# Recurrent gates of a two-block kernel: fp32 matmuls replaced by three passes over high and low parts

## The chip, the cores and the metric

The kernel runs on one core of a Trainium2 chip. The metric is the device time of one execution in microseconds. Before the change it is 2959.23 us, the median of three runs (2958.3 to 2960.57).

## The reference, cut to what matters

Two transformer-like blocks run one after the other on a sequence of 1024 positions with 1024 channels, all in fp32. The change is in the recurrent branch of the second block. For each of 8 groups of 128 channels, with z the projected input:

```python
u = centred_depthwise_conv(u, conv_w, conv_b)      # out[t] = bias + sum_j u[t-2+j] * w[j], j = 0..3, zeros outside
# rg_lru, for each of two directions:
r_gate = sigmoid(block_diag_linear(u, w_a, b_a))
i_gate = sigmoid(block_diag_linear(u, w_i, b_i))
log_a = -8 * r_gate * softplus(-lam)
a = exp(log_a)
bx = sqrt(max(-expm1(2 * log_a), 0)) * (i_gate * u)
h = linear recurrence h[t] = a[t] * h[t-1] + bx[t]  # forwards, or backwards
y_rec = ((h_fwd + h_bwd) * gelu(y_branch)) @ w_rec_o
```

The input of the convolution is `z @ w_in + b_in`, so the input bias stands in front of the taps.

## The kernel before, in words

Activations are stored with channels on the 128 partitions and the 1024 positions along the free axis. A full projection of 128 output channels is a "job" (`job`, L625 to L643): for 8 blocks of input channels, TensorE multiplies high weights by high input, high weights by low input, and low weights by high input, each in two halves of 512 columns, in the fp32r type. A job is thus 48 matmuls of 128x512. It goes into one of two double banks of PSUM, `PJ[0]` and `PJ[1]`. GpSimd (`split`, L499 to L513) makes the high and low weights of each job from the raw weights: a one-column operation (L507), the high part (L508), the low part (L513). It starts on the weights of a job when the job two earlier is done. VectorE takes the product out of PSUM with `take` (L1751 to L1754), which multiplies by the reciprocal of the norm, and so frees the bank.

The recurrent stage has 8 blocks of channels m = 0 to 7 (`rec_round`, L1003 to L1028). Each block has four jobs and the gates: with q = 2m + the first round, TensorE does job (q,0), the input of the convolution; job (q,1), the gelu branch; then the gates; then job (q+1,0) and job (q+1,1), the two output gates, whose results go to DRAM. Block 0 does job (q+1,0) ahead of the gates. The gates are four products (direction d, gate g) of a 128x128 block-diagonal weight by the convolution's result `RU`, in fp32, two halves each, into the other half of PSUM, `PX`: gate g has columns 1024g to 1024g+1023. Each waits for ScalarE to have read the same PSUM columns of the direction before (L1020, semaphore `r_sig`), and increments `r_gates`.

VectorE's order for block m (`rec_block`, L2272 to L2301) is: take of the gelu branch into T[0] (L2275), both input gates times `RU` (L2278), the low part of the last block's output (L2270), two squares for the root (L2284), take of job (q+1,0) into the scratch `RC` (L2285; the profile calls it RU after its name string), per direction a product and a scan (L2288, L2290), the sum (L2294), times gelu (L2296), take of job (q+1,1) into `RC` (L2299), and then the convolution of block m+1 (`rec_conv`, L2251 to L2266). That last part first waits until the DMA that stores `RC` to DRAM has landed (L2255), takes job (q,0) of the next block, adds the input bias (L2258), and applies tap 2 with the convolution's bias (L2263) and taps 0, 1 and 3 (L2266, all into T[1], which the code calls `RU` and the profile TT). The last one increments `r_conv`, which TensorE awaits (L1014).

ScalarE (`rec_gates`, L1576 to L1603) applies the sigmoid to each gate (L1585, L1587), writes the high part of the last block's output (L1574), and does the tanh, exponentials, root and gelu. SyncE (L449 to L473) issues the weight loads, the loads of the gate weights `WG` (two buffers, by the block's parity) and the stores of `RC`. Its queue is in order, so each wait in it holds what is behind it.

In the loops each VectorE instruction that is wrapped in a `Tally` is followed by a wait for its own completion; where the next one has an operand whose address depends on the loop's counter, that address is computed in between.

## Time and profile before

| | |
|---|---|
| Median of three runs | 2959.23 us |
| The profiled execution, its own time | 2958.95 us |
| Its span, first to last instruction | 2957.1 us |
| TensorE busy | 2900.3 us, 98% of the span |
| TensorE weight loads | 2328.4 us, 79% |
| VectorE busy | 1875.0 us, 63% |
| GpSimd busy | 1274.2 us, 43% |
| ScalarE busy | 1024.3 us, 35% |
| Mean granted TensorE clock | 0.998 of full speed |
| Recurrent stage, first gates of block 0 to the last block's output | 1475 to 1858 us of the span |
| Fp32 gate matmuls (L1022) | 128 records, 56.4 us in that stretch |

The span is the time from the first to the last instruction of the profiled execution; the execution's own time is 1.85 us longer. Busy shares are over the whole span. The recurrent stage is 13% of it.

### The profile page before, as it was taken

Reading aid. Unit: us, or ns where it says so; the run is one execution under the profiler, and the core shown is the slowest. Engines: PE = TensorE matmul, PEld = TensorE weight load, DVE = VectorE, ACT = ScalarE, POOL = GpSimd, SP = SyncE. Lnnn points to the kernel's source line nnn. Section 1 sums busy time; section 2 is a strip of 40 time slices with the busy share of each in tenths; the row PEclk is TensorE's granted clock in tenths of the full one; section 3 lists DMA queues with packets and bytes.
Section 4 is the critical chain, followed back from the end, with each engine's and each line's share of the span. In section 5 each row is a group of like instructions: output and inputs, shape, how many; then the busy total and the mean of one; then the engine's idle time right before and its main releaser. Section 6 shows DMA issues by size and latency. Waiting matters only on the chain.

```text
span 2957.1 us, 37163 instructions
## 1 busy us (share of the span) xinstructions
PE 2900.3 (98%) x13952; PEld 2328.4 (79%) x13952; DVE 1875.0 (63%) x1863; ACT 1024.3 (35%) x1419; POOL 1274.2 (43%) x1043
## 2 busy tenths in 40 slices
PE   9999999989999999999999999999999999999998
PEld 7887778866878888888777777888688788888886
DVE  7998764444575787776565656221675867777764
ACT  4116751033343332223253435112732534233321
POOL 0003323321364777763333332332433647777760
PEclk9999999999999999999999999999999999999999
DMA  3131021220133423232312121421431234232231
GB/s 143 50 75 49 2 100 43 78 79 22 36 110 101 154 96 107 98 107 85 114 61 79 60 75 60 164 105 50 181 142 44 82 101 144 98 124 100 100 114 57
DMA packets 77839, 265.27 MB, mean 90 GB/s; under 512 B 7552, under 2 KB 8064, under 8 KB 74368
## 3 DMA queue, kind: packets, MB, share of 16 engines
q1 hardware_dynamic: 57552, 183.89, 18.7%
q10 hardware_dynamic: 20144, 79.44, 7.4%
q8 instruction: 94, 1.54, 0.2%
q14 instruction: 49, 0.40, 0.0%
HBM read 208.25 MB, written 52.95 MB: 88 GB/s over the span
## 4 chain that ended last, share of the span: by engine, by line
PE 82%; DVE 8%; ACT 4%; DMA 3%; issue 1%; POOL 1%; ACTq 0%; DVEq 0%; SPq 0%; POOLq 0%
PE psum L640 50%; PE psum L923 15%; PE psum L974 3%; PE psum L1137 3%; PE psum L1022 2%; DMA raw<-weights 2%; PE psum L745 1%; DMA hid<-TT 1%; PE psum L761 1%; PE psum L775 1%; PE psum L889 1%; DVE SX L2058 1%; PE psum L1066 1%; PE psum L1075 1%; PE psum L1088 1%
## 5 line engine op out<-in xcount | busy, mean ns | idle before, releaser
L640 PE MATMUL psum<-A_hi,w_hi 128*128 128x512 f32 x1536 | 478.8, 393 | 2.4 <-POOL w_lo L519 1.2
L640 PE MATMUL psum<-A_lo,w_hi 128*128 128x512 f32 x1536 | 473.3, 389 | 0.0
L640 PE MATMUL psum<-A_hi,w_lo 128*128 128x512 f32 x1536 | 472.9, 389 | 0.0
L507 POOL TENSOR_TENSOR small<-par 128x1 f32<-128x1 f32 x149 | 39.8, 267 | 1003.2 <-PE psum L640 841.2
L640 PEld LDWEIGHTS psum<-A_hi,w_hi 128*128 128x128 f32 x1536 | 287.1, 188 | 69.0 <-issue 6.9
L513 POOL TENSOR_TENSOR w_lo<-raw,w_hi 128x1024 fp32r<-128x1024 f32 (+1 forms) x133 | 331.8, 2495 | 11.1
L640 PEld LDWEIGHTS psum<-A_hi,w_lo 128*128 128x128 f32 x1536 | 288.4, 188 | 60.2
L640 PEld LDWEIGHTS psum<-A_lo,w_hi 128*128 128x128 f32 x1536 | 288.4, 188 | 60.2
L640 PE MATMUL psum<-B_hi,w_hi 128*128 128x512 f32 x832 | 258.0, 391 | 1.1 <-DVE B_lo L2270 1.1
L640 PE MATMUL psum<-B_hi,w_lo 128*128 128x512 f32 x832 | 256.2, 389 | 0.0
L640 PE MATMUL psum<-B_lo,w_hi 128*128 128x512 f32 x768 | 236.5, 389 | 0.0
L923 PE MATMUL psum<-XS,w_hi 128*128 128x512 f32 x768 | 236.3, 389 | 0.0
L923 PE MATMUL psum<-XS,W 128*128 128x512 f32 x864 | 211.8, 389 | 0.5 <-POOL w_lo L591 0.5
L923 PEld LDWEIGHTS psum<-XS,W 128*128 128x128 f32 x864 | 161.9, 188 | 34.9 <-POOL w_lo L591 1.3
L531 POOL TENSOR_SCALAR P<-P,small 128x704 f32<-128x704 f32 x64 | 54.2, 860 | 313.3 <-DVE small L1887 313.3
L640 PEld LDWEIGHTS psum<-B_hi,w_hi 128*128 128x128 f32 x832 | 155.9, 188 | 35.5 <-issue 1.6
L640 PEld LDWEIGHTS psum<-B_hi,w_lo 128*128 128x128 f32 x832 | 156.2, 188 | 32.6
L640 PEld LDWEIGHTS psum<-B_lo,w_hi 128*128 128x128 f32 x768 | 144.2, 188 | 30.0
L923 PEld LDWEIGHTS psum<-XS,w_hi 128*128 128x128 f32 x768 | 144.2, 188 | 29.9
L1436 ACT ACTIVATE XS<-XSF 128x1024 fp32r<-128x1024 f32 x84 | 89.3, 1063 | 224.9 <-PE psum L923 100.8
L974 PE MATMUL psum<-SX,WX_hi 128*128 128x512 f32 x512 | 158.4, 391 | 7.1 <-DVE SX L2058 7.1
L508 POOL TENSOR_SCALAR w_hi<-raw 128x1024 fp32r<-128x1024 f32 (+1 forms) x149 | 152.7, 1025 | 0.0
(348 smaller groups left out, 5439.6 us busy)
## 6 DMA issues: line engine op xcount, KB each, us to landing
raw<-weights SPq DMA_DIRECT2D x256, 512.0 KB, 3.7
hid<-TT ACTq DMA_DIRECT2D x60, 512.0 KB, 2.7
XSF<-hid SPq DMA_DIRECT2D x48, 512.0 KB, 5.3
BM<-rel_bias ACTq DMA_DIRECT2D x8, 1152.0 KB, 8.7
gate_spill<-RU SPq DMA_DIRECT2D x16, 512.0 KB, 3.2
ULF<-hid SPq DMA_DIRECT2D x6, 1024.0 KB, 7.0
x_spill<-H ACTq DMA_DIRECT2D x1, 4096.0 KB, 11.8
R<-gate_spill ACTq DMA_DIRECT2D x8, 512.0 KB, 4.6
```

What stands on the lines that cost most here:

```text
L507: pool.tensor_tensor(small[:, 12:13], par[:, 0:1], par[:, 0:1], ALU.mult)
L508: hi = pool.tensor_scalar(w_hi[:, s, 0:kb], raw[:, s, 0:kb], 1.0, 1.0, ALU.mult, ALU.mult)
L513: pool.tensor_tensor(w_lo[:, s, 0:kb], raw[:, s, 0:kb], f32(w_hi[:, s, 0:kb]), ALU.subtract).then_inc(S["w_split"], 1)
L531: pool.tensor_scalar(probs, probs, rsums[p % 3][:, h:h + 1], 1.0, ALU.mult, ALU.mult).then_inc(S["probs"], 1)
L640: last = pe.matmul(PJ[s][:, c:c + step], w[:, s, k, :], b[:, k, c:c + step], start=(k == 0 and i == 0), stop=(k == kblocks - 1 and i == 2))
L745: last = pe.matmul(pair_bank(p, h)[:, at_key:at_key + n], Q[rows, m, query:query + P], moving, start=True, stop=True)
L761: last = pe.transpose(turned_to(h, side)[:, P * k:P * k + P], P1[h][p % 3][:, key:key + P], ident[:])
L923: last = pe.matmul(bank, w[a][:, at_w + i, :], XS[layer][:, x, b, i, :], start=(i == 0 and t == 0), stop=(i == 1 and t == 2))
L974: last = pe.matmul(bank, WX[a][:, slot, k, :], moving[b][:, k, :], start=(k == 0 and i == 0), stop=(k == 3 and i == 2))
L1022: last = pe.matmul(PX[:, 1024 * g + HALF * h:1024 * g + HALF * h + HALF], WG[slot][:, 2 * d + g, :], RU[:, HALF * h:HALF * h + HALF], star ...
L1137: last = pe.matmul(fin_bank(n), w, x[:, k, half_of(h)], start=(k == 0 and i == 0), stop=(k == KB - 1 and i == 2))
L1436: tallies["st_hi"](act.activation(x[:, i, 0], xf[:, i, 1], ACT.Copy))
```

## The change

TensorE now does each gate as three fp32r passes: high weight by high input, low weight by high input, high weight by low input. In direction 0 both gates' first two passes come first, then a new wait for the low input (`r_low`), then the two third passes. In direction 1 the three passes of a gate stand together. GpSimd splits the gate weights once per block (`gate_split`), behind the weight splits of round q and ahead of those of round q+1. The gate weights have one buffer, and the low part is written over the raw weights; SyncE loads the next block's only when this block's four gates are done, and this wait stands ahead of the two weight loads of the next block's round q. VectorE no longer adds the input bias as an operation: it is folded into constants (`edge`), made once, with corrections for the first two columns and the last. The last tap is computed twice, once into the high part `RUH` (the type rounds it) and once into `RU`, and the low part `RUL` is their difference. `RUH` lies in Z[1]'s memory, `RUL` in that of `RC`.

```diff
@@ memory @@
-        WG = [at(f"WG{i}", o_h + KIB4 * 7 + 2048 * i, [4, P]) for i in range(2)]
+        WG = at("WG", o_h + KIB4 * 7, [4, P])
+        WGH, WGL = at("WGH", o_h + KIB4 * 7 + 2048, [4, P], F32R), at("WGL", o_h + KIB4 * 7, [4, P], F32R)
+        RUL, RUH = at("RUL", o_h, [SEQ], F32R), at("RUH", o_h + KIB4 * 6, [SEQ], F32R)
@@ SyncE @@
                 if m == 0:
                     sp.wait_ge(S["spilled"], 16)
-                    for slot in range(2):
-                        load_gates(slot, slot)
+                    load_gates(0)
+                    sp.wait_ge(S["r_gates"], 4)
+                    load_gates(1)
             with sp.Fori(1, 4) as i:
                 for par_ in range(2):
                     m = 2 * i + par_
-                    sp.wait_ge(S["r_gates"], 4 * m - 4)
-                    load_gates(m, par_)
+                    sp.wait_ge(S["r_gates"], 4 * m)
+                    load_gates(m)
@@ GpSimd @@
-            splits(ROUNDS["rec_in"], ROUNDS["qkv2"] + 6)
+            def gate_split(m):
+                pool.wait_ge(S["wg"], 16 * m + 16)
+                if not (isinstance(m, int) and m == 0):
+                    pool.wait_ge(S["r_gates"], 4 * m)
+                pool.tensor_tensor(small[:, 12:13], par[:, 0:1], par[:, 0:1], ALU.mult)
+                chain(pool.tensor_scalar(WGH[:], WG[:], 1.0, 1.0, ALU.mult, ALU.mult))
+                pool.tensor_tensor(WGL[:], WG[:], f32(WGH[:]), ALU.subtract).then_inc(S["wg_split"], 1)
+            for s in range(2):
+                split(ROUNDS["rec_in"], s)
+            for s in range(2):
+                split(ROUNDS["rec_in"] + 1, s)
+            gate_split(0)
+            with loop(pool, 1, KB, {chain: 5}) as m:
+                for s in range(2):
+                    split(2 * m + ROUNDS["rec_in"], s)
+                gate_split(m)
+                for s in range(2):
+                    split(2 * m + (ROUNDS["rec_in"] + 1), s)
+            splits(ROUNDS["rec_out"], ROUNDS["qkv2"] + 6)
@@ TensorE, rec_round @@
-                pe.wait_ge(S[f"wg{slot}"], (m // 2 + 1) * 16 if isinstance(m, int) else wg_value)
+                pe.wait_ge(S["wg_split"], m + 1)
+                def gate(d, g, w, x, start, stop):
+                    for h in range(2):
+                        last = pe.matmul(PX[:, 1024 * g + HALF * h:1024 * g + HALF * h + HALF], w[:, 2 * d + g, :],
+                                         x[:, half_of(h)], start=start, stop=stop)
+                    return last
                 for d in range(2):
                     for g in range(2):
                         if d or not first:
                             pe.wait_ge(S["r_sig"], 4 * m + (2 * d + g - 1))
-                        for h in range(2):
-                            last = pe.matmul(PX[:, 1024 * g + HALF * h:1024 * g + HALF * h + HALF],
-                                             WG[slot][:, 2 * d + g, :], RU[:, HALF * h:HALF * h + HALF],
-                                             start=True, stop=True)
-                        last.then_inc(S["r_gates"], 1)
+                        gate(d, g, WGH, RUH, True, False)
+                        gate(d, g, WGL, RUH, False, False)
+                        if d:
+                            gate(d, g, WGH, RUL, False, True).then_inc(S["r_gates"], 1)
+                    if d == 0:
+                        pe.wait_ge(S["r_low"], m + 1)
+                        for g in range(2):
+                            gate(d, g, WGH, RUL, False, True).then_inc(S["r_gates"], 1)
@@ VectorE, once, before lam_ready @@
+            bias, own = (par[:, at:at + KB] for at in (PARAMS["b_in"] + B_U, PARAMS["rec_conv_b"]))
+            taps = [par[:, PARAMS["rec_conv_w"] + KB * j:PARAMS["rec_conv_w"] + KB * j + KB] for j in range(REC_TAPS)]
+            for n, j, sign in ((0, 1, -1.0), (1, 0, -1.0), (2, 3, -1.0), (3, 2, 1.0)):
+                chain(dve.scalar_tensor_tensor(edge[:, n, :], taps[j], sign, bias, ALU.mult, ALU.mult))
+            chain(dve.tensor_tensor(edge[:, 0, :], edge[:, 0, :], edge[:, 1, :], ALU.add))
+            chain(dve.tensor_tensor(edge[:, 3, :], edge[:, 3, :], own, ALU.add))
+            for n in (0, 2):
+                chain(dve.tensor_tensor(edge[:, 3, :], edge[:, 3, :], edge[:, n, :], ALU.subtract))
@@ VectorE, rec_conv @@
-                chain(dve.tensor_scalar(RC[:], RC[:], pcol("b_in", m + B_U), None, ALU.add))
-                for j in (2, 0, 1, 3):
-...
+                raw_taps, at_m = RC, slice(m, m + 1) if isinstance(m, int) else bass.ds(m, 1)
+                w = [pcol("rec_conv_w", m + KB * j) for j in range(REC_TAPS)]
+                chain(dve.tensor_scalar(RU[:], raw_taps[:], w[2], edge[:, 3, at_m], ALU.mult, ALU.add))
+                chain(dve.scalar_tensor_tensor(RU[:, 1:SEQ], raw_taps[:, 0:SEQ - 1], w[1], RU[:, 1:SEQ], ALU.mult, ALU.add))
+                chain(dve.scalar_tensor_tensor(RU[:, 0:SEQ - 1], raw_taps[:, 1:SEQ], w[3], RU[:, 0:SEQ - 1], ALU.mult, ALU.add))
+                chain(dve.tensor_tensor(RU[:, SEQ - 1:SEQ], RU[:, SEQ - 1:SEQ], edge[:, 2, at_m], ALU.add))
+                first_two = lambda t: t[:, 0:2].rearrange("p (a b) -> p a b", b=1)
+                chain(dve.tensor_tensor(first_two(RUH), first_two(RU), edge[:, 0:2, at_m], ALU.add))
+                last_tap = raw_taps[:, 0:SEQ - 2], w[0], RU[:, 2:SEQ]
+                tl["r_conv"](dve.scalar_tensor_tensor(RUH[:, 2:SEQ], *last_tap, ALU.mult, ALU.add))
+                chain(dve.tensor_tensor(first_two(RU), first_two(RU), edge[:, 0:2, at_m], ALU.add))
+                chain(dve.scalar_tensor_tensor(RU[:, 2:SEQ], *last_tap, ALU.mult, ALU.add))
+                tl["r_low"](dve.tensor_tensor(RUL[:], RU[:], f32(RUH[:]), ALU.subtract))
```

## Rows read from the trace of the kernel before

**Rows 1.** The page, chain that ended last: shares of the span by engine

```profile
PE 82%; DVE 8%; ACT 4%; DMA 3%; issue 1%; POOL 1%; ACTq 0%; DVEq 0%; SPq 0%; POOLq 0%
```

**Rows 2.** Busy time by stretch, one block (stretch, length, busy and count, clock, DMA share, GB/s)

```profile
1667.30:1717.70 50.40, 50.40 (x210) 39.08 (x209) 30.73 (x20) 21.05 (x19) 16.99 (x12) 1.00 0.20 68
```

**Rows 3.** The chain in order of time, two pieces of one block (start us, us, what)

```profile
1717.83 6.87 PE psum L1022 x16
1724.70 43.53 PE psum L640 x192
```

**Rows 4.** Timeline, PE and ACT during the gates (start us, us, engine, line, idle before)

```profile
1717.67 7.03 PE L1022 MATMUL psum<-TT,WG 128*128 128x512 f32 x16
1719.69 1.11 ACT L1585 ACTIVATE R<-psum,par 128x1024 f32<-128x1024 f32 x1 [23.12 <-PE psum L1022]
1724.83 1.11 ACT L1587 ACTIVATE I<-psum,par 128x1024 f32<-128x1024 f32 x1 [0.60 <-PE psum L1022]
```

**Rows 5.** Timeline, PE weight loads during the gates

```profile
1717.44 0.41 PEld L1022 LDWEIGHTS psum<-TT,WG 128*128 128x128 f32 x2
1720.86 0.43 PEld L1022 LDWEIGHTS psum<-TT,WG 128*128 128x128 f32 x2 [0.42 <-ACT R L1585]
```

**Rows 6.** Timeline, DVE in the second half of a block, up to the next gates

```profile
1747.08 3.17 DVE L2290 TENSOR_TENSOR_SCAN Z<-R,I 128x1024 f32<-128x1024 f32 x1
1750.28 3.23 DVE L2294 TENSOR_TENSOR Z<-Z,Z 128x1024 f32<-128x1024 f32 x1
1753.64 1.22 DVE L2296 TENSOR_TENSOR Z<-Z,acc 128x1024 f32<-128x1024 f32 x1
1755.09 1.22 DVE L1754 TENSOR_TENSOR RU<-psum,rstd 128x1024 f32<-128x1024 f32 x1 [0.23 <-DVE Z L2296]
1759.80 1.22 DVE L1754 TENSOR_TENSOR RU<-psum,rstd 128x1024 f32<-128x1024 f32 x1 [3.48 <-DMA gate_spill<-RU]
1761.17 0.75 DVE L2258 TENSOR_SCALAR RU<-RU,par 128x1024 f32<-128x1024 f32 x1
1762.12 0.82 DVE L2263 TENSOR_SCALAR TT<-RU,par 128x1024 f32<-128x1024 f32 x1 [0.20 <-DVE RU L2258]
1763.09 1.28 DVE L2266 SCALAR_TENSOR_TENSOR TT<-RU,par,TT 128x1022 f32<-128x1022 f32 x1 [0.15 <-DVE TT L2263]
1764.53 2.71 DVE L2266 SCALAR_TENSOR_TENSOR TT<-RU,par,TT 128x1023 f32<-128x1023 f32 x2 [0.15 <-DVE TT L2266]
```

**Rows 7.** Timeline, POOL in the same stretch

```profile
1747.06 1.05 POOL L508 TENSOR_SCALAR w_hi<-raw 128x1024 fp32r<-128x1024 f32 x1
1748.19 4.24 POOL L513 TENSOR_TENSOR w_lo<-raw,w_hi 128x1024 fp32r<-128x1024 f32 x1
...
1758.72 2.40 POOL L513 TENSOR_TENSOR w_lo<-raw,w_hi 128x1024 fp32r<-128x1024 f32 x1
1768.38 0.19 POOL L507 TENSOR_TENSOR small<-par 128x1 f32<-128x1 f32 x1 [7.26 <-PE psum L640]
1768.53 1.04 POOL L508 TENSOR_SCALAR w_hi<-raw 128x1024 fp32r<-128x1024 f32 x1
```

**Rows 8.** Groups by form, POOL's splits at 512 columns (busy us, mean ns)

```profile
L513 POOL TENSOR_TENSOR w_lo<-raw,w_hi 128x512 fp32r<-128x512 f32 x8 | 11.1, 1392 | 0.7
L508 POOL TENSOR_SCALAR w_hi<-raw 128x512 fp32r<-128x512 f32 x8 | 4.9, 617 | 0.0
```

**Rows 9.** Timeline, DVE where the small constants are made

```profile
556.73 0.18 DVE L2008 TENSOR_SCALAR small<-LAM 128x16 f32<-128x16 f32 x1
558.66 1.23 DVE L1754 TENSOR_TENSOR XQ<-psum,rstd 128x1024 f32<-128x1024 f32 x1 [1.76 <-PE psum L640]
```

**Rows 10.** Block 0: timeline of DVE and PE, and from the page the weight loads' landing

```profile
1488.47 1.23 DVE L2284 SCALAR_TENSOR_TENSOR Z<-t,Z 128x1024 f32<-128x1024 f32 x1 [2.43 <-ACT t L1597]
1493.68 0.70 PE L640 MATMUL psum<-A_hi,w_hi 128*128 128x512 f32 x2 [0.48 <-DVE RU L1754]
raw<-weights SPq DMA_DIRECT2D x256, 512.0 KB, 3.7
```

More of the change, by code:

```diff
@@ L224, in build @@
         XPT = [at(f"XPT{i}", o_a + 32768 + 8192 * i, [2, SEQ]) for i in range(2)]
-        LAM = at("LAM", o + 1536, [4, 16])
+        LAM, edge = at("LAM", o + 1536, [4, 16]), at("edge", o + 1792, [4, KB])
         RU, RC = T[1], at("RU", o_h, [SEQ])
@@ L269, in build @@
                  "u_hi u_sq u_lo st_hi st_sum st_lo st_weights st_done st_read hid0 hid1 hx_a hx_b hx_c hx_d sx_in us_split pair_sums pair_hi us_done us_copied us_read us_left us_right spilled std_out std_in "
-                 "wg0 wg1 r_conv r_scan r_gates r_sig r_z r_sq r_root r_y r_out r_hi r_lo "
+                 "wg wg_split r_conv r_low r_scan r_gates r_sig r_z r_sq r_root r_y r_out r_hi r_lo "
                  "g_sig g_out0 g_out1 g_in0 g_in1 mixed_out0 mixed_out1 mixed_in gates_in att_sum split_hi split_lo x_back2 "
@@ L1000, in _, with rec_round @@
             mlp("ff", A, B, 2, 0)
-            def rec_round(m, slot, first=False):
+            def rec_round(m, first=False):
                 q = 2 * m + ROUNDS["rec_in"]
@@ L1028, in rec_round @@
                 job(q + 1, 1, A)
-            rec_round(0, 0, first=True)
-            rec_round(1, 1)
-            with pe.Fori(1, 4) as i:
-                wg_value = 16 * i + 16
-                rec_round(2 * i, 0)
-                rec_round(2 * i + 1, 1)
+            rec_round(0, first=True)
+            with pe.Fori(1, KB) as m:
+                rec_round(m)
             rounds("rec_out", 4, B, ready=(S["r_lo"], [k + 1 for k in range(KB)]))
@@ L1746, in _ @@
             ones = ("glu_first fin_acc norm_lo norm_acc rope_made masked attended ln_sum ln_centred ln_added ln_scaled ln_lo "
-                    "std_made m_made x_max x_probs x_lo u_lo st_sum st_lo st_weights st_read us_read us_left us_right r_conv r_scan r_sq r_out r_lo att_sum split_lo "
+                    "std_made m_made x_max x_probs x_lo u_lo st_sum st_lo st_weights st_read us_read us_left us_right r_conv r_low r_scan r_sq r_out r_lo att_sum split_lo "
                     "y_ready lam_ready").split()
@@ L2257, in rec_conv @@
                 dve.wait_ge(free[0], q + 1)
-                chain(dve.tensor_scalar(RC[:], RC[:], pcol("b_in", m + B_U), None, ALU.add))
-                for j in (2, 0, 1, 3):
-                    w = pcol("rec_conv_w", m + KB * j)
-                    a, b = max(0, 2 - j), min(SEQ, SEQ + 2 - j)
-                    if j == 2:
-                        chain(dve.tensor_scalar(RU[:], RC[:], w, pcol("rec_conv_b", m), ALU.mult, ALU.add))
-                    else:
-                        done = tl["r_conv"] if j == 3 else chain
-                        done(dve.scalar_tensor_tensor(RU[:, a:b], RC[:, a + j - 2:b + j - 2], w, RU[:, a:b], ALU.mult, ALU.add))
+                raw_taps, at_m = RC, slice(m, m + 1) if isinstance(m, int) else bass.ds(m, 1)
[11 more added lines that the diff above has]
+                tl["r_low"](dve.tensor_tensor(RUL[:], RU[:], f32(RUH[:]), ALU.subtract))
             def rec_out_lo(m):
@@ L2304, in _ @@
             rec_block(0, first=True)
-            rec_per = {chain: 2 + 3 + 4, tl["r_conv"]: 1, tl["r_sq"]: 2, tl["r_scan"]: 2, tl["r_out"]: 1, tl["r_lo"]: 1}
+            rec_per = {chain: 2 + 3 + 7, tl["r_conv"]: 1, tl["r_low"]: 1, tl["r_sq"]: 2, tl["r_scan"]: 2, tl["r_out"]: 1, tl["r_lo"]: 1}
             with loop(dve, 1, KB - 1, rec_per) as m:
```

4 lines of the change are left out of this document (2 added, 2 removed).

## The prediction

> **What bounds the kernel now.** I read the chain of waits on the page first: TensorE is 82% of what ended last [rows 1]. Then the busy time by stretch for one block of the recurrent stage: 50.40 us, TensorE busy in all of them, VectorE in 30.73, and the clock granted in full (1.00, the 2.4 GHz level) [rows 2]. The chain in order of time says what the 50.40 us are: 192 passes of four jobs in 43.53 us, so 0.2267 us each, and 16 gate passes in 6.87 us, so 0.429 us each [rows 3]. A gate matmul in fp32 is thus two passes, 0.859 us in all. This pair of pieces repeats from block 2 to block 7 within 0.01 us. So in this stage TensorE is the bound, and it waits for nobody.
>
> The next question is how near the second bound is. I call the start of a block's first gate matmul G (1717.67), and the next one G' (1717.67 + 50.40 = 1768.07). The last sigmoid ends at 1725.94, G + 8.27 [rows 4]. VectorE's chain then ends in the convolution of the next block, whose last tap ends at 1767.24, G' - 0.83 [rows 6]. TensorE's first weight load for the gates stands 0.23 ahead of the matmul and 0.06 behind whoever releases it (1720.86 after the sigmoid's end at 1720.80) [rows 4, 5], so a release must come by G' - 0.29. The slack is 0.54 us in a loop of 50.40. Whatever VectorE gets to do between a sigmoid and the gates is on the path almost at once.
>
> **The change part by part.**
>
> TensorE, gates. 16 slow passes per block become 24 fast ones (four gates, two halves, three passes): 24 x 0.2267 = 5.44 us for 6.87, at the clock of [rows 2] and the pass time of [rows 3]; a gain of 1.43 if nothing waits. Something does. In direction 0 eight passes end at 1.81, the third passes of gate 0 at 2.27, of gate 1 at 2.72. The sigmoid of gate 0 starts 0.30 after its last pass (1719.69 against 1717.67 + 4 x 0.429 = 1719.39) and takes 1.11 [rows 4]: it ends at 3.68. Direction 1's first gate overwrites the same columns and must wait for it; with 0.06 and 0.23 its first matmul is at 3.97, where TensorE would have been ready at 2.72. This wait of 1.25 was hidden before, because the passes were slow (third gate at 8 x 0.429 = 3.43 after G, sigmoid over at 3.13). The second gate of direction 1, at 5.33, has its sigmoid done by about 4.9. Gates end at 3.97 + 12 x 0.2267 = 6.69: 0.18 less than before. The last sigmoid ends at 6.69 + 0.30 + 1.11 = 8.10, 0.17 earlier. So of 1.43 only 0.18 per block are left before the new wait for the low part is counted.
>
> On fp32 passes the Trainium skill ("FP8 and Floating Point Precision", TensorE Precision Notes) says that true FP32 takes four passes through the array. By that a gate matmul would be 4 x 0.2267 = 0.907 and the gates 7.25, the saving 1.81 before waits; the trace has 0.859 [rows 3], and as the waits decide, the sum would stay.
>
> VectorE, convolution. From the start of its take, S, the order was: take 1.23, bias 0.75, tap 2 0.82, three taps of 1.28, with gaps of 0.15 to 0.20: 7.44 us [rows 6]. The gap is 0.15 where the next operation has one address that depends on the loop counter, 0.20 with two, and 0.03 where it has none (scan to sum, 1750.25 to 1750.28). The new order: take to 1.23; tap 2 from 1.43 to 2.24; two taps to 3.68 and 5.11; two tiny ones, 0.18 each [rows 9] plus a gap of 0.15, to 5.77; the high tap 5.92 to 7.20, which is r_conv; a tiny one to 7.53; the last tap again, 7.68 to 8.96; the difference, gap 0.03, 1.23 long, to 10.22, which is r_low. So r_conv comes 0.24 earlier than now and is on time. r_low comes 3.0 behind it, and TensorE wants it 1.81 - 0.29 = 1.52 after G'.
>
> Where S is. Now it is 1759.80 = G' - 8.27 [rows 6]. It hangs on the last sigmoid by VectorE's and ScalarE's chain and by the DMA that stores `RC`, 4.7 us after the take before it; TensorE's four jobs behind the gates are as long as before, so relative to G' it stays but for 0.02.
>
> GpSimd against VectorE. [Rows 6 and 7] show that operations of the two that read SBUF on both sides don't overlap. The scan of 1747.08 meets w_hi (1747.06 to 1748.11) and takes 3.17 us; the sum at 1750.28 waits behind w_lo until 1752.43 and ends 1.08 later; w_lo itself took 4.24 in place of 2.40, because the scan was ahead of it. The take, which reads PSUM, ran unstretched at 1759.80 beside w_lo. And where GpSimd's next operation is queued, it is in before VectorE's next one.
>
> This gives two new meetings. (a) `gate_split` starts when w_lo is done, at 1752.43. Its tiny operation waits for the sum; its high part then gets in at 1753.52, before L2296 at 1753.64. At 512 columns it takes 0.62 [rows 8], so L2296 ends at 1754.14 + 1.08 = 1755.22 in place of 1754.86: +0.36 on S. The low part (1.3 to 1.4) then runs beside a DMA wait and costs nothing. S = G' - 7.89. (b) GpSimd's split for job (q+1,1) starts with the gates, its tiny operation at G' + 0.31 (1768.38), its high part at + 0.46 [rows 7]. That was beside an idle VectorE. Now the last tap is running, to G' - 7.89 + 8.96 = + 1.07; the high part gets in there, ahead of the difference by 0.02, and holds to + 2.12; the difference ends 1.08 later, at + 3.20. The third passes start 0.29 later, at 3.49, in place of 1.81: a wait of **1.68 us**.
>
> A block then takes 43.53 + 6.69 + 1.68 = 51.90 us, 1.50 more than 50.40. The bounds for this wait: 0 if the low part is covered; 3.5 if both operations of `gate_split` go ahead of L2296 (0.62 + 1.39 for 0.36, and a further meeting). I take 1.68, since the same order of the two engines stands in every steady block of the trace.
>
> Block 0. SyncE now holds the weights of the next block's first jobs until its gates are done, at about 1482. They land 3.7 or more later [rows 10], so near 1487, and are split from there to about 1491, where they were split at 1475 beside an idle VectorE. In that time the squares run (1488.47) [rows 10], and the take behind them is what TensorE already waits for, 0.48 at 1493.68 [rows 10]. Between no loss, if the squares fit between the two halves, and 2.1, if they wait for w_lo as well, I take +0.8, because the high part alone would hold the first square for under 0.2 and the second meets w_lo's end. Weights themselves are in time: job (q,0) starts after 1493. In later blocks these loads have a whole job, 10.9 us, of room, and the one buffer for gate weights has 30; both at nothing.
>
> Constants. Eight operations of at most 0.21 us, 1.7 in all, in front of a take that has waited 1.76 us for TensorE [rows 9]; covered, and if not, 0.2.
>
> Sum: 0.8 for block 0; six periods from block 1's gates to block 7's, 6 x 1.50 = 9.0; the gates of block 7, 1.68 - 0.18 = 1.5, after which the chain to the last output is as it was. Together 11.3 us on the profiled execution's 2958.95: **2970.2 us**. The profiled execution is 0.28 under the median of the three runs (2959.23), far below the uncertainty of the sum.
>
> **The rivals.** 0.2% of the time is 5.9 us, about what a measurement of this kernel can tell from no change.
>
> The low part is covered (not slower). Then only the 0.18 counts: 2957.5. It needs r_low by G' + 1.52, so S at G' - 8.70 and no meeting. For it: VectorE waits 3.48 us for a DMA ahead of S, and two of its operations in this block are stretched by 2 us by GpSimd; if a shift of 0.3 us frees one of these, S comes earlier. Against: the order is the same in every block, and the change delays rather than advances it. 0.14.
>
> Half of it: the difference gets in ahead of GpSimd's high part. r_low is then G' + 2.33, the wait 0.81, the block 51.03: 0.8 + 6 x 0.63 + 0.63 = 5.2, so 2964.2. The order there hangs on 0.02 us. 0.12.
>
> More of it: both gate-weight operations ahead of L2296, the block near 53.5: about 2981. 0.07; against it, VectorE's queued operation got the port before GpSimd's second one each time it waited.
>
> The passes as such (faster): if TensorE's waits did not exist, 8 x 1.43 = 11.4 less, 2947.5. It would need PSUM columns to be overwritten before the sigmoid has read them, which the code's wait excludes, unless the sigmoid starts much sooner after three short passes. 0.05.
>
> **How the numbers follow.** The main case has 0.62; its own range is 2966 to 2975, for block 0 and the length of tiny operations. Taking in the half case and part of the covered and the longer one, the range is 2960 to 2977. Faster by over 0.2%: 0.05. Within: the covered case, and most of the half case, 0.24. Slower: 0.71.
>
> **What would show it.** The gates of a steady block would be 24 passes over about 8.4 us, with a wait of some 1.7 ahead of the ninth group, released by VectorE's difference, and one of 1.2 released by the sigmoid of gate 0; the period near 51.9; the difference stretched to about 2.3 us in every block; L2296's operation near 1.6. If TensorE's only wait in the gates is the sigmoid's and the period is 50.2, the sum is wrong at S; if the period is under 50.2, it is wrong at TensorE's order.

## The result, and the profile after

| | before | after |
|---|---|---|
| median of 11 runs each, us | 2961.62 (2958.3 to 2963.63) | 2968.29 (2967.3 to 2971.26) |
| span of the profiled execution, us | 2957.1 | 2966.1 |
| mean granted clock of TensorE | 0.998 | 0.998 |

The ratio is 1.0027, with a 95% interval of 1.0019 to 1.0035: the change costs 5.6 to 10.4 us. The 2961.62 are a median over more runs than the 2959.23 that the prediction started from.

The page of after: span, busy time by engine, and the chain that ended last by engine.

```profile
span 2966.1 us, 37393 instructions
PE 2895.1 (98%) x14016; PEld 2340.0 (79%) x14016; DVE 1907.2 (64%) x1903; ACT 1024.9 (35%) x1419; POOL 1317.7 (44%) x1067
...
PE 76%; DVE 13%; ACT 5%; DMA 2%; issue 1%; POOL 1%; ACTq 0%; DVEq 0%; SPq 0%; POOLq 0%
```

TensorE held 82% of the chain before [rows 1]. It holds 76% now, and VectorE has 13% for 8%: TensorE waits for VectorE somewhere. (The shares say which work ended last, not what was lost: the waits below are 16.7 us together.) The waits of TensorE in the recurrent stage (line waited at, releaser: us in total, times, longest) say where.

```profile
PE psum L1043 <- ACT R L1615: 6.7, 8, 0.9
PE psum L1043 <- DVE RUL L2308: 6.4, 7, 1.1
PE psum L664 <- DVE RU L1784: 2.5, 1, 2.5
PE psum L664 <- DVE B_lo L2312: 1.1, 1, 1.1
```

The first three are the three waits that the prediction named: the sigmoid of gate 0 (in all 8 blocks), the low part (in 7 of the 8, all but block 0) and the take that block 0 ends with. The fourth, B_lo, is the end of the stage.

The stretch of one block, to be held against [rows 2] (columns as there):

```profile
1672.30:1723.60 51.30, 49.56 (x217) 40.37 (x216) 34.02 (x25) 21.06 (x19) 21.99 (x15) 1.00 0.20 66
```

A block takes 51.30 us in place of 50.40, and TensorE is idle for 51.30 - 49.56 = 1.74 of them. The clock stayed at 1.00, its 2.4 GHz level. VectorE has 3.29 us more to do, GpSimd 5.00 more, both with the time in which they hold each other up.

The timeline of TensorE, ScalarE and VectorE in the gates of the block after it, and of what comes just ahead (start us, us, engine, line, operation, idle before). It answers to [rows 4] and the end of [rows 6].

```profile
1715.79 1.23 DVE L1784 TENSOR_TENSOR RU<-psum,rstd 128x1024 f32<-128x1024 f32 x1 [3.54 <-DMA gate_spill<-RU]
...
1721.66 1.28 DVE L2305 SCALAR_TENSOR_TENSOR RUH<-RU,par,TT 128x1022 fp32r<-128x1022 f32 x1
1722.98 0.16 DVE L2306 TENSOR_TENSOR TT<-TT,edge 128x2 f32<-128x2 f32 x1
1723.17 1.28 DVE L2307 SCALAR_TENSOR_TENSOR TT<-RU,par,TT 128x1022 f32<-128x1022 f32 x1
1723.63 0.62 PE L1043 MATMUL psum<-RUH,WGH 128*128 128x512 f32 x2
1723.94 0.57 POOL L510 TENSOR_TENSOR small<-par 128x1 f32<-128x1 f32 x1 [7.25 <-PE psum L664]
1724.47 1.05 POOL L511 TENSOR_SCALAR w_hi<-raw 128x1024 fp32r<-128x1024 f32 x1
1724.49 2.10 DVE L2308 TENSOR_TENSOR RUL<-TT,RUH 128x1024 fp32r<-128x1024 f32 x1
1724.99 0.61 PE L1043 MATMUL psum<-RUH,WGL 128*128 128x512 f32 x2
1726.65 1.20 PE L1043 MATMUL psum<-RUL,WGH 128*128 128x512 f32 x4 [1.05 <-DVE RUL L2308]
1727.53 1.11 ACT L1615 ACTIVATE R<-psum,par 128x1024 f32<-128x1024 f32 x1 [24.97 <-PE psum L1043]
1728.69 0.73 PE L1043 MATMUL psum<-RUH,WGH 128*128 128x512 f32 x2 [0.85 <-ACT R L1615]
```

Read it from the gates' start, 1723.63. The last tap ends at 1724.45. GpSimd's w_hi starts at 1724.47, VectorE's difference only at 1724.49. Both read SBUF, and the difference becomes 2.10 us long where it needs 1.22 when nothing is in its way. It ends at 1726.59, 2.96 us after the gates began, and 0.06 later TensorE goes on with the third passes, for which it had been ready after eight passes. All that follows is later by that: gate 0's sigmoid starts 3.90 after the gates' start and the first matmul of direction 1 waits for it.

The Trainium skill ("SBUF — State Buffer", Who interferes with whom) says that a VectorE instruction with two inputs from SBUF contends with a GpSimd instruction that reads SBUF, that the pair of ports they share is an exclusive lock, and that the order of issue decides who blocks. The trace agrees: 2.10 us here, and 1.23 for the take at 1715.79, which has PSUM for an input and ran beside w_lo (1714.29 to 1716.69).

The other meeting, that of gate_split with L2338 (L2296 before), in the same view further on:

```profile
1760.53 0.62 POOL L607 TENSOR_SCALAR WGH<-WG 128x512 fp32r<-128x512 f32 x1
1760.64 1.58 DVE L2338 TENSOR_TENSOR Z<-Z,acc 128x1024 f32<-128x1024 f32 x1
1761.24 2.14 POOL L608 TENSOR_TENSOR WGL<-WG,WGH 128x512 fp32r<-128x512 f32 x1
```

VectorE's multiplication by gelu takes 1.58 us for 1.22, the forecast 0.36 more.

**Where the time went.** I compare the stage from the matmul of its norm's statistics to TensorE's restart on the last block's output. It took 408.90 us before and takes 416.45 now, 7.55 more. With G0 to G7 for the starts of the eight blocks' gates, read from the timeline:

| | to G1 from G0 | G1 to G2 | next five, sum | G7 to end | stage |
|---|---|---|---|---|---|
| before | 40.77 | 50.52 | 5 x 50.40 | 39.37 | 408.90 |
| after | 41.94 | 51.53 | 256.50 | 40.25 | 416.45 |
| difference | +1.17 | +1.01 | +4.50 | +0.88 | +7.55 |

From block 1 on the seven blocks lose 6.39, 0.91 each, and block 0 loses 1.17. The rest up to the spans' difference of 9.0 is no part of the change as far as I can show: this execution was 1.13 later already where the stage begins, and other kernels' executions begin it at 1449.4 to 1453.0.

### The profile page after: what moved, and what is told of

It is laid out like the page before. It is cut to its first block, busy times and chain, and to the rows that moved or that the text cites. A ratio compares the mean times of both kernels' runs of the same rounds, so it can differ in the third digit from the quotient of the medians.

```text
span 2966.1 us, 37393 instructions
## 1 busy us (share of the span) xinstructions
PE 2895.1 (98%) x14016; PEld 2340.0 (79%) x14016; DVE 1907.2 (64%) x1903; ACT 1024.9 (35%) x1419; POOL 1317.7 (44%) x1067
## 4 chain that ended last, share of the span: by engine, by line
PE 76%; DVE 13%; ACT 5%; DMA 2%; issue 1%; POOL 1%; ACTq 0%; DVEq 0%; SPq 0%; POOLq 0%
PE psum L664 42%; PE psum L947 15%; PE psum L998 5%; PE psum L1167 3%; DVE Z L2332 1%; PE psum L769 1%; PE psum L785 1%; PE psum L799 1%; DMA raw<-weights 1%; PE psum L1043 1%; PE psum L913 1%; DVE SX L2096 1%; DVE Z L2326 1%; PE psum L1118 1%; PE psum L1105 1%
```

## The experiments

My theory is the prediction's: the low part comes late, because GpSimd's high part for job (q+1,1) and that of gate_split get in ahead of VectorE, and this wait is all of the loss but block 0's. One rival was that the three passes themselves, or the wait for the sigmoid, cost more than the slow passes did. Another was that the loss lies in what goes with them, the longer work of GpSimd and the changed order of loads and spills.

**Leave the wait out.** The third passes read the high part again, so the gates leave out the low input and TensorE doesn't wait for it, while VectorE and GpSimd do all that they did. ScalarE's tanh waits for the low part instead.

```diff
                         if d:
-                            gate(d, g, WGH, RUL, False, True).then_inc(S["r_gates"], 1)
+                            gate(d, g, WGH, RUH, False, True).then_inc(S["r_gates"], 1)
                     if d == 0:
-                        pe.wait_ge(S["r_low"], m + 1)
                         for g in range(2):
-                            gate(d, g, WGH, RUL, False, True).then_inc(S["r_gates"], 1)
+                            gate(d, g, WGH, RUH, False, True).then_inc(S["r_gates"], 1)
@@ ScalarE, ahead of the tanh @@
+                act.wait_ge(S["r_low"], m + 1)
```

> The changed kernel, but the third pass of each gate reads the high input again, and TensorE waits for no low part (so the low input is left out of the gates; VectorE still makes it). Theory A, the wait for the low part is what the change costs in a steady block: the period falls from 51.3 to 50.2, and the time by about 7 x 1.2 = 8 us against the changed kernel, to about the time of the kernel before. Theory B, VectorE's chain sets the period whatever TensorE waits for: the period stays at 51.3 and a wait appears at the first gate.

Measured 2959.98 against 2960.06, ratio 0.9999 (0.9989 to 1.0008); the stage 408.05 us, its steady period 50.13 to 50.15. TensorE's one wait in the gates is left, and the timeline shows its floor:

```profile
1719.25 0.62 PE L1043 MATMUL psum<-RUH,WGH 128*128 128x512 f32 x2
...
1721.83 1.11 ACT L1614 ACTIVATE R<-psum,par 128x1024 f32<-128x1024 f32 x1 [23.57 <-PE psum L1043]
1722.99 0.73 PE L1043 MATMUL psum<-RUH,WGH 128*128 128x512 f32 x2 [0.86 <-ACT R L1614]
```

The sigmoid starts 2.58 after the gates' start and direction 1 at 3.74; with the wait these were 3.90 and 5.06, so the wait cost 1.32 in that block, and 51.30 - 50.13 = 1.17 in the steady period. The first rival falls: without the wait three passes are 0.27 us per block faster than two slow ones (50.13 against 50.40). Block 0 keeps its loss here, with 41.83 to the second gates.

**Take away what makes it late.** GpSimd's split for job (q+1,1) waits until the low part is done.

```diff
                 gate_split(m)
-                for s in range(2):
-                    split(2 * m + (ROUNDS["rec_in"] + 1), s)
+                split(2 * m + (ROUNDS["rec_in"] + 1), 0)
+                pool.wait_ge(S["r_low"], m + 1)
+                split(2 * m + (ROUNDS["rec_in"] + 1), 1)
```

> The changed kernel, but GpSimd starts the weight split that fell on the gates (job (q+1,1)) only when the low part is made. Theory A, this split's high part holds VectorE's difference back: the difference takes 1.23 in place of 2.10, the wait for it falls from 1.2 to 0.3, the period from 51.3 to 50.4, the time by 6 us. Theory B, the difference is simply late and GpSimd only stretches its record: period 51.3, the same time.

Measured 2961.79 against 2960.06, ratio 1.0005 (0.9995 to 1.0015), and the stage 410.20. Of the waits for the low part one of 0.3 us was left:

```profile
PE psum L1044 <- DVE RUL L2309: 0.3, 1, 0.3
```

and the timeline of VectorE and GpSimd has the two in the other order, each at full speed:

```profile
1721.99 1.23 DVE L2309 TENSOR_TENSOR RUL<-TT,RUH 128x1024 fp32r<-128x1024 f32 x1
1723.29 0.19 POOL L510 TENSOR_TENSOR small<-par 128x1 f32<-128x1 f32 x1 [8.91 <-DVE RUL L2309]
```

One line of GpSimd's program takes back 6.25 of the stage's 7.55 us. The steady periods are 50.33 to 50.49, as expected: the low part is ready 1.83 to 2.00 after the gates' start, so the third passes still begin up to 0.2 late (1.81 would be in time). The second rival falls for the steady blocks: all of GpSimd's work is still there.

**Move gate_split out of the way of the multiplication by gelu.**

```diff
                     pool.wait_ge(S["r_gates"], 4 * m)
+                    pool.wait_ge(S["r_out"], m)
```

> The changed kernel, but GpSimd splits the gate weights only when VectorE has finished the multiplication by gelu. Theory A: that multiplication is 1.22 long again and not 1.58, all of VectorE's chain up to the low part comes 0.36 earlier, the period falls by 0.36, the time by 2 us. Theory B, the wait for the DMA swallows the 0.36: no change.

Measured 2966.36 against 2960.06, ratio 1.0021 (1.0011 to 1.0030), stage 416.10: in sum hardly anything gained. The periods tell another story: 43.07, 57.05, and then 50.13 from block 2 on. The timeline of a steady block:

```profile
1712.41 1.23 DVE L2339 TENSOR_TENSOR Z<-Z,acc 128x1024 f32<-128x1024 f32 x1
...
1725.79 1.28 DVE L2308 SCALAR_TENSOR_TENSOR TT<-RU,par,TT 128x1022 f32<-128x1022 f32 x1
1727.11 1.23 DVE L2309 TENSOR_TENSOR RUL<-TT,RUH 128x1024 fp32r<-128x1024 f32 x1
1727.12 1.26 POOL L510 TENSOR_TENSOR small<-par 128x1 f32<-128x1 f32 x1 [7.26 <-PE psum L665]
```

With its 0.36 us saved, VectorE's last tap ends at 1727.07, 0.26 after the gates' start (1726.81), before GpSimd's split arrives at 0.31. The difference runs first, at full speed, and the wait for the low part is gone: 0.36 us upstream are worth 1.17 downstream, where I had expected only the 0.36. That is the flip on which the "half of it" rival hung, but it doesn't hang on the 0.02 us that the prediction named. In after the last tap ends 0.58 to 0.92 behind the gates' start, later than the split's arrival at 0.31 in every block, and at each of these distances w_hi follows the tap by 0.02 and the difference by 0.03. By these rows what decides is whether the tap is over when GpSimd's operations are there, and for that it had to end a few tenths of a microsecond sooner. Here it ends at 0.04 to 0.30 in the blocks from 2 on. But block 1 took 57.05, because there the order went the wrong way. VectorE and TensorE of that block:

```profile
1519.26 1.04 DVE L2307 TENSOR_TENSOR TT<-TT,edge 128x2 f32<-128x2 f32 x1
1520.33 3.48 DVE L2308 SCALAR_TENSOR_TENSOR TT<-RU,par,TT 128x1022 f32<-128x1022 f32 x1
1525.13 1.19 PE L1044 MATMUL psum<-RUL,WGH 128*128 128x512 f32 x4 [3.66 <-DVE RUL L2309]
```

and the busy time by stretch (PE, PEld, DVE, ACT, POOL, clock, DMA share, GB/s):

```profile
1521.20:1525.00 3.80, 0.27 (x2) 0.00 (x0) 3.77 (x2) 0.00 (x0) 1.54 (x1) 1.00 0.00 0
1525.13:1528.00 2.87, 2.02 (x6) 1.40 (x7) 1.22 (x1) 1.76 (x2) 0.00 (x0) 0.74 0.00 0
1528.00:1532.00 4.00, 4.00 (x10) 3.07 (x10) 0.00 (x0) 1.58 (x2) 0.00 (x0) 0.50 0.02 4
```

The tap alone takes 3.48 for 1.28, TensorE stands idle for 3.66 us, and behind that its clock is granted at 0.50, the 1.2 GHz level: 4.00 us are filled by 10 passes, where at full clock they hold 17 or 18. The two together made the 57.05: of the 6.92 us over the steady period, 3.95 are the third passes' later start (5.76 behind the gates' start for 1.81), and the other 2.97 come behind it, where the clock is low.

**Load the next block's weights before the gates' weights**, as it was before the change, to get block 0's loss back.

```diff
                 if m:
+                    sp.wait_ge(S["r_gates"], 4)
+                    load_gates(1)
                     spill_gate(m - 1, 0)
...
                     load_gates(0)
-                    sp.wait_ge(S["r_gates"], 4)
-                    load_gates(1)
```

> The changed kernel, but SyncE issues block 1's first two weight loads ahead of its wait for block 0's gates. Theory A, block 0's loss comes from the split that these late loads push onto the squares: TensorE's wait of 2.5 at the start of block 1 goes back to 0.5 and the time falls by 2 us. Theory B, that loss comes from elsewhere (the gate weights' split in block 0): no change.

Measured 2973.95 against 2960.06, ratio 1.0046 (1.0029 to 1.0062): slower, where a gain was expected. The wait that it was meant for did go:

```profile
1497.22 0.70 PE L664 MATMUL psum<-A_hi,w_hi 128*128 128x512 f32 x2 [0.49 <-DVE RU L1784]
...
1521.68 2.21 DVE L2306 TENSOR_TENSOR TT<-TT,edge 128x2 f32<-128x2 f32 x1
1521.79 1.22 PE L1043 MATMUL psum<-RUH,WGH 128*128 128x512 f32 x2 [2.56 <-DVE RUH L2305]
```

That is 0.49 at the take, as [rows 10] had 0.48, against 2.54 in after. But everything in block 1 then stood elsewhere against GpSimd's splits. TensorE waited 2.56 us for the high part itself, and an operation on two columns took 2.21 us for 0.16, since w_lo held the port from 1520.66. The granted clock was 0.72 over the 9 us from 1521. The first two periods were 42.58 and 54.64, against 41.94 and 51.53. So block 0's wait does come from the load order, as forecast, but removing it alone doesn't give its time back. The stage took 420.02, 3.57 more than in after. The profiled execution was also 2.9 us later than that of after where the stage begins, ahead of all that this edit touches, and what that comes from is open.

**Make VectorE's chain longer by one operation**, between the last tap and the difference.

```diff
                 chain(dve.scalar_tensor_tensor(RU[:, 2:SEQ], *last_tap, ALU.mult, ALU.add))
+                chain(dve.tensor_scalar(RU[:], RU[:], 1.0, None, ALU.mult))
                 tl["r_low"](dve.tensor_tensor(RUL[:], RU[:], f32(RUH[:]), ALU.subtract))
```

> The changed kernel with one more VectorE operation per block, a multiplication by 1 over the whole convolution result, 0.75 to 0.81 us alone, between the last tap and the difference. Theory A, the wait for the low part is on the path and GpSimd takes every gap between VectorE's operations: the added operation waits for the high part of GpSimd's split, and the difference then for its low part as well (2.4 us); the low part comes 3.1 later, the period goes from 51.3 to 54.4, the time up by 20 us or more. Theory B, only VectorE's own work counts: 0.8 per block, 6 us in all. Theory C, the wait is not on the path: no change.

Measured 2998.87 against 2960.66, ratio 1.0127 (1.0110 to 1.0144): the stage 446.29, 29.8 more than the change's, from an operation that needs 0.7 by itself. VectorE and TensorE in the gates of block 6:

```profile
1796.88 1.57 DVE L2308 TENSOR_SCALAR TT<-TT 128x1024 f32<-128x1024 f32 x1
1798.49 3.24 DVE L2309 TENSOR_TENSOR RUL<-TT,RUH 128x1024 fp32r<-128x1024 f32 x1
1801.78 2.07 PE L1043 MATMUL psum<-RUL,WGH 128*128 128x512 f32 x4 [3.59 <-DVE RUL L2309]
```

Both operations are stretched by GpSimd, the second one by w_lo instead of w_hi. I had expected periods of 54.4 and got 55.8 to 56.7. The busy time by stretch has the difference:

```profile
1797.90:1801.70 3.80, 0.29 (x2) 0.00 (x0) 3.77 (x2) 0.00 (x0) 2.67 (x2) 0.81 0.00 0
...
1804.00:1807.00 3.00, 2.68 (x6) 2.15 (x7) 0.00 (x0) 1.38 (x2) 0.00 (x0) 0.50 0.00 0
1807.00:1820.00 13.00, 13.00 (x58) 10.72 (x57) 4.67 (x4) 8.93 (x8) 0.42 (x1) 1.00 0.28 101
```

Again the clock is at 0.50 for the passes behind a wait of 3.59 us, and back at 1.00 from 1807. One block of the run took 51.62, in spite of the added operation: there it got in 0.02 ahead of w_hi, was 0.69 us long, and only the difference behind it was stretched, to 1.95. The mechanism holds, and what a given delay costs depends on which side of a meeting it ends.

**The bias in the tap constants alone**, with the slow fp32 gates and the kernel before for all the rest.

```diff
-                chain(dve.tensor_scalar(RC[:], RC[:], pcol("b_in", m + B_U), None, ALU.add))
...
+                chain(dve.tensor_scalar(RU[:], RC[:], w[2], edge[:, 3, at_m], ALU.mult, ALU.add))
+                chain(dve.scalar_tensor_tensor(RU[:, 1:SEQ], RC[:, 0:SEQ - 1], w[1], RU[:, 1:SEQ], ALU.mult, ALU.add))
...
+                tl["r_conv"](dve.scalar_tensor_tensor(RU[:, 2:SEQ], RC[:, 0:SEQ - 2], w[0], RU[:, 2:SEQ], ALU.mult, ALU.add))
```

> The kernel before, with its fp32 gates, and only the input bias moved into the constants (VectorE's part of the change without the high and low parts). TensorE sets the period there, so it stays at 50.4; the convolution ends 0.5 us earlier, which can show once, at block 1's gates, where TensorE waited for it. Time as before, within 1 us. If the constants cost something (the edge columns' small operations, the eight made once), it is slower by up to 0.5 per block.

Measured 2959.90 against 2960.66, ratio 0.9997 (0.9987 to 1.0007); the stage 408.39, periods 50.40 as before. The constants cost nothing that shows. What the shorter convolution is worth shows once, as expected: block 1's gates come 40.38 after block 0's, for 40.77. In the steady blocks its end was hidden before too, and the median is level.

**Start the convolution's take earlier.** In the trace of after VectorE waits 3.54 us for the store of `RC` ahead of it. Here the take before it goes to `T[0]` and is stored from there.

```diff
-                sp.dma_start(block_of(io["gate_spill"], m + KB * s), RC[:]).then_inc(S[f"g_out{s}"], 16)
+                source = T[0] if s and not (isinstance(m, int) and m == 0) else RC
+                sp.dma_start(block_of(io["gate_spill"], m + KB * s), source[:]).then_inc(S[f"g_out{s}"], 16)
...
-                if not (isinstance(m, int) and m == 0):
-                    dve.wait_ge(S["g_out1"], 16 * m)
+                if isinstance(m, int) and m == 1:
+                    dve.wait_ge(S["g_out1"], 16)
                 take(q, 0, RC[:], rstd[:])
...
+                if not first:
+                    dve.wait_ge(S["g_out1"], 16 * m)
                 take(2 * m + ROUNDS["rec_in"], 1, T[0][:], rstd[:])
...
-                    take(2 * m + (ROUNDS["rec_in"] + 1), 1, RC[:], rstd[:])
+                    take(2 * m + (ROUNDS["rec_in"] + 1), 1, T[0][:], rstd[:])
```

> The changed kernel, but from block 1 on the second output gate goes to DRAM from T[0], which is free by then, so that the convolution need not wait for that DMA. Theory A (VectorE's chain is too late because of that wait of 3.4 us): the convolution starts when its job is done, some 10.7 ahead of the gates; GpSimd's split of that moment then lies on its taps and gives back 2 to 3 us; the low part comes about in time, the period falls to 50.2, the time by some 7 us against the changed kernel. Theory B (GpSimd's splits alone decide): period 51 or more.

Measured 2961.19 against 2960.66, ratio 1.0001 (0.9991 to 1.0010); the stage 409.71. VectorE's timeline ahead of the gates at 1720.26:

```profile
1709.58 1.23 DVE L1785 TENSOR_TENSOR RU<-psum,rstd 128x1024 f32<-128x1024 f32 x1 [0.71 <-PE psum L665]
1710.99 2.86 DVE L2299 TENSOR_SCALAR TT<-RU,par,edge 128x1024 f32<-128x1024 f32 x1 [0.19 <-DVE RU L1785]
...
1720.32 1.22 DVE L2309 TENSOR_TENSOR RUL<-TT,RUH 128x1024 fp32r<-128x1024 f32 x1
```

The DMA's 3.54 are gone, and even with a tap stretched to 2.86 us the low part is ready 1.28 after the gates' start, in time. The steady period is 50.14, which is the period with no low wait at all. So the loss can be had back without leaving anything out, but not yet turned into a gain: the sigmoid's wait is left, and block 0 to 1 grew to 43.54.

**All together.** On top of that: GpSimd's splits of round q+1 wait for the low part, the loads go first, and the three passes of a gate stay together, so that gate 0's sigmoid can start after six passes instead of ten.

```diff
                 gate_split(m)
+                pool.wait_ge(S["r_low"], m + 1)
...
                         gate(d, g, WGL, RUH, False, False)
-                        if d:
-                            gate(d, g, WGH, RUL, False, True).then_inc(S["r_gates"], 1)
-                    if d == 0:
-                        pe.wait_ge(S["r_low"], m + 1)
-                        for g in range(2):
-                            gate(d, g, WGH, RUL, False, True).then_inc(S["r_gates"], 1)
+                        if d + g == 0:
+                            pe.wait_ge(S["r_low"], m + 1)
+                        gate(d, g, WGH, RUL, False, True).then_inc(S["r_gates"], 1)
```

> As the last one, and GpSimd starts both splits of round q+1 only when the low part is made, block 1's first weight loads go ahead of SyncE's wait for block 0's gates, and each gate's three passes stand together, in direction 0 too. Theory A: the low part is there before the gates, so nothing waits for it; a gate is 1.36 us, the sigmoids of direction 0 are over when direction 1 needs their columns but for 0.3, the gates take 5.8 and the period is 49.3. The time falls by 7 x 1.1 and some 1 in block 0 below the kernel before: 2952, ratio 0.997. Theory B, a new wait takes its place (GpSimd's late splits hold job (q+1,0)): period above 50.

Measured 2950.40 against 2960.66, ratio 0.9965 (0.9951 to 0.9980): faster than both kernels. The stage takes 400.53, 8.37 less than before; its steady period is mostly 49.22. Busy time of one block:

```profile
1664.00:1713.20 49.20, 49.20 (x217) 40.43 (x216) 33.30 (x24) 21.07 (x19) 20.84 (x16) 1.00 0.20 69
```

TensorE is busy in all of it again, as in [rows 2], and 1.2 us sooner done; of the passes' saving of 1.43 per block 1.18 is there. From G0 to G1 it takes 39.35. In TensorE's waits of the stage the sigmoid doesn't appear any more:

```profile
PE psum L666 <- DVE B_lo L2311: 1.1, 1, 1.1
PE psum L1045 <- DVE RUL L2307: 0.7, 1, 0.7
PE psum L666 <- DVE RU L1783: 0.5, 1, 0.5
```

**The same, with the low passes last**, as the change has them.

```diff
                         gate(d, g, WGL, RUH, False, False)
-                        if d + g == 0:
-                            pe.wait_ge(S["r_low"], m + 1)
-                        gate(d, g, WGH, RUL, False, True).then_inc(S["r_gates"], 1)
+                        if d:
+                            gate(d, g, WGH, RUL, False, True).then_inc(S["r_gates"], 1)
+                    if d == 0:
+                        pe.wait_ge(S["r_low"], m + 1)
+                        for g in range(2):
+                            gate(d, g, WGH, RUL, False, True).then_inc(S["r_gates"], 1)
```

> The all-parts version (v2_all) with one thing as in the change: in direction 0 both third passes come last. Nothing waits for the low part here. Theory A, this order alone makes TensorE wait for the sigmoid of gate 0 (1.13 us between the last pass of direction 0 and the first of direction 1 in the changed kernel, 0.12 in v2_all): period 50.1 in place of 49.2, the time 7 us over v2_all, near 2957. Theory B, the order is indifferent once the low part is early: period 49.2.

Measured 2958.0 against 2961.62, ratio 0.9990 (0.9980 to 0.9999). The stage takes 406.66 and the period is 50.16, 0.94 more. The sigmoid's wait is back:

```profile
PE psum L1045 <- ACT R L1617: 6.8, 8, 0.9
```

So once the low part is in time, the order that puts it last is itself a cost, of about 0.9 us per block. It delays gate 0's sigmoid, for which direction 1's first passes have to wait.

**The control: the schedule of that kernel with the slow gates.** The kernel before, with the store from `T[0]` and with GpSimd's splits of round q+1 held until r_conv.

```diff
+            with loop(pool, 1, KB, {chain: 4}) as m:
+                for s in range(2):
+                    split(2 * m + ROUNDS["rec_in"], s)
+                pool.wait_ge(S["r_conv"], m + 1)
+                for s in range(2):
+                    split(2 * m + (ROUNDS["rec_in"] + 1), s)
```

> The kernel before, fp32 gates and input bias as they were, with the scheduling parts of v2_all only: the second output gate stored from T[0], and GpSimd's splits of round q+1 only when the convolution is done. Theory A, TensorE alone sets the period there, so these parts are worth nothing without the fast passes: period 50.4, time within 1 us of the kernel before. Theory B, the gain of v2_all comes from the schedule: period 49.3 to 50.0, time 4 us or more lower.

Measured 2959.57 against 2961.62, ratio 0.9996 (0.9987 to 1.0006), periods 50.40. The schedule brings nothing where TensorE's passes fill the block (only block 0 gains, 40.34 for 40.77), so the gain of the combined kernel in the steady blocks is that of the three passes, let through. The moved bias isn't in this control; by itself it left the period at 50.40 as well.

## Why the prediction was right, and where its sum was off

The predicted time was 2970.2 us, in a range of 2960 to 2977; measured were 2968.29. The direction and the mechanism were those of the likeliest case. By its own steps:

- **Gates on TensorE.** "Of 1.43 only 0.18 per block are left": the run without the low wait has 50.13 to 50.15 for the forecast 50.22, and the sigmoid starts 2.58 after the gates' start for 2.57. Only the matmul behind it came 0.23 sooner than I put it (3.74 for 3.97), as it stands in the timeline together with its weight load. Right.
- **L2296 stretched by 0.36 (a).** Measured 1.58 - 1.22. Right, and the run that moved gate_split away confirms the cause: 1.23 us there.
- **S = G' - 7.89.** The take starts at 1715.79 with the gates at 1723.63, G' - 7.84; over blocks 1 to 7 it is 7.73 to 8.09, 7.97 in the mean. Right within 0.1 in the mean.
- **The difference behind GpSimd's high part, by 0.02 (b).** 1724.49 against 1724.47. The order was right, and is shown by turning it around in two ways. What the prediction read into the 0.02 was not: it took it for a margin that a small shift could turn, but w_hi is 0.01 to 0.02 ahead in all seven blocks although the tap's end moves by 0.34 between them.
- **The low wait of 1.68.** This is the term that was mis-sized: it cost 1.17 in the steady period, and 1.32 in the block shown. The low part was ready at G' + 2.96 in that block and at G' + 2.84 in the mean of the seven, not 3.20. I had given each operation behind the high tap a gap of 0.15 and the tiny one 0.18, but these operations have gaps of 0.03 and 0.16. Another 0.10 went at the restart: gate 0's third passes end 0.64 after the release (the sigmoid's start, 1727.53, less 0.30, less 1726.59), for 0.29 + 0.45. The first gaps were of the right size (1717.21, 0.20 behind the take); I took the rule for an address that depends on the loop counter and applied it to operations that, from their 0.03, seem to behave as if they had none.
- **The period.** 51.3 where I had 51.90, so 0.9 more per block in place of 1.50, seven times (six periods and the last gates): 6.4 in all for 10.5.
- **Block 0.** +1.17 for the +0.8, within 0 to 2.1. The wait ahead of job (q,0) grew from 0.48 to 2.54, by nearly the whole upper bound: the squares did wait for w_lo. The period grew by less, because other parts of the change shorten it: the bias-only run has 40.38 for 40.77, and the run with the low passes last, in which this wait is 0.5 again, has 39.87. By this estimate nearly all of the wait's 2.06 is on the path and the rest gives back about 0.9 (that run moves GpSimd's splits too, so the shares are not shown apart). The +0.8 had the wait too small and left that gain out. GpSimd and VectorE around it, in after:

```profile
1487.78 1.05 POOL L511 TENSOR_SCALAR w_hi<-raw 128x1024 fp32r<-128x1024 f32 x1
1488.92 2.40 POOL L516 TENSOR_TENSOR w_lo<-raw,w_hi 128x1024 fp32r<-128x1024 f32 x1
1489.12 3.27 DVE L2326 SCALAR_TENSOR_TENSOR Z<-t,Z 128x1024 f32<-128x1024 f32 x1 [2.44 <-ACT t L1627]
```

The squares took 3.27 us for 1.23, behind w_lo, as the upper bound had it. Cause and place are those forecast, but that 1.17 came near 0.8 is partly luck; the run with the loads first took the wait back to 0.49.
- **Constants.** Covered, as put at nothing: the run with the bias alone shows no loss.
- **Half of it.** The prediction put 5.2 us on the case in which the difference is not held up. The run that turns the order around by a wait is that case, and its stage is 1.30 longer than before's: its low part is ready 1.83 to 2.00 behind the gates' start in the steady blocks, not 2.33.
- **Sum.** 11.3 forecast. The stage has 7.55, the medians differ by 6.7, and the ratio's interval is 5.6 to 10.4 us. So the forecast of 2970.2, only 1.9 us off, was nearer than its sum, which was 3.8 too large for the stage. The rest of its closeness is luck: the median of before was 2961.62 in these runs and not 2959.

Of the rivals, "the passes as such" had its condition right: it needs the sigmoid to start much sooner after three short passes. That is what the kernel with a gate's passes together does, after the low part had been made early. I hadn't seen that the order of passes decides it.

What stays open: why block 1 of the run with the late gate_split, and of the one with the loads first, meets GpSimd's splits so differently from the blocks behind it. The traces show how its loss divides between the third passes' later start and the time behind it (3.95 and 2.97 in the one, 1.63 and 1.48 over after's block 1 in the other), but no run took the clock's part away.

## What to carry to other kernels

An operation that becomes shorter on the bounding engine gives back only what its inputs and its consumers allow: work out, pass by pass, when each result is wanted and when it is there, before counting the saving. Where one queued operation on another engine decides who gets a port first, a few tenths of a microsecond upstream are worth a whole operation's length, in both directions. The gap seen between the two starts (0.02 us here) doesn't tell how much is needed to turn the order: look at when each of the two was ready. So put the order there by a wait, and judge such edits in combination: of the three steps tried alone two came out level with the kernel before and one lost, and together with the pass order they gave 8.4 us. And put those passes last that nobody waits for: here they were put last because their input was late, and that made the sigmoid late.

## What the hardware showed that I had not expected

- **The clock behind a wait.** In the middle of a busy stage TensorE's granted clock fell to 0.50 (1.2 GHz level) behind waits of 3.66 and 3.59 us, and was back at 1.00 some 5 to 8 us after TensorE had gone on. Over the 9 us around the wait of 2.56 in block 1 with the loads first it averaged 0.72, and 0.52 from 1523 to 1525. While it is low a gate pass takes twice as long, so a delay of VectorE's costs more than its own length (periods of 55.8 to 56.7 for 54.4). The waits of 1.05 and 0.85 in one block of after left the clock at 1.00, and so did that of 2.54 in block 0.
- **Tiny operations are not exempt.** One on 2 columns took 2.21 us for 0.16 when w_lo was there first. Three of them stand in the new convolution, each with its own chance of this.
- **Gaps on VectorE.** Between the last operations of the convolution they are 0.03 to 0.04 us (1722.94 to 1722.98, 1724.45 to 1724.49), ahead of its first operations 0.14 to 0.20.
- **Who gets in.** GpSimd's w_hi was ahead of the difference by 0.01 to 0.02 us in all seven blocks of after that have this meeting. With gate_split moved the difference ran at full speed (1.22 to 1.24) in all the steady ones. The lead of 0.01 to 0.02 stayed the same while the tap in front ended anywhere from 0.58 to 0.92 behind the gates' start, so it is no measure of how near the order was to turning. The order held from block to block, so an edit that is large enough (0.36 us here) flips all of them at once.
